# A mixer layer on eight cores: the opening in groups of four tiles, own tokens first, and weights laid out by partition

**Profiler page.** How to read it: one execution, slowest core, us unless ns; L and a number is a source line. 1 busy time by engine, 2 the same in 40 slices (tenths; PEclk the granted TensorE clock), 3 DMA queues, 4 the chain that set the end, 5 groups by cost and what they waited for, 6 DMA issues and landing times.

```text
span 1077.1 us, 26598 instructions; the slowest of 8 cores (1069.6 to 1077.1 us)
## 1 busy us (share of the span) xinstructions
PE 946.8 (88%) x9250; PEld 641.9 (60%) x9360; DVE 573.1 (53%) x1497; ACT 550.8 (51%) x830; POOL 362.8 (34%) x519
## 2 busy tenths in 40 slices
PE   1256998999989899898999889999999899999995
PEld 1245556666666666566666578888888543444462
DVE  1276447456564745655474536565565521224788
ACT  1187584865656566565657536666666511211110
POOL 2246224143322514333262112222222277623332
PEclk9998899999999999999999989999999999999998
DMA  9996130030301203030152302222255056788973
GB/s 171 211 281 127 33 55 6 12 51 2 60 2 27 35 12 50 2 60 3 26 75 27 55 2 36 36 36 37 36 74 124 6 86 110 106 179 142 183 184 146
DMA packets 58176, 78.25 MB, mean 73 GB/s; under 512 B 5568, under 2 KB 48320, under 8 KB 57792
## 3 DMA queue, kind: packets, MB, share of 16 engines
q0 software_dynamic: 42640, 38.80, 27.6%
q1 hardware_dynamic: 13536, 37.30, 10.5%
q10 hardware_dynamic: 1872, 0.44, 0.3%
HBM read 103.80 MB, written 11.53 MB: 107 GB/s over the span
## 4 chain that ended last, share of the span: by engine, by line
PE 69%; DVE 11%; issue 8%; DMA 7%; ACT 3%; POOL 1%; DVEq 0%; SPq 0%; ACTq 0%; POOLq 0%
PE PS L1533 14%; PE PS L855 12%; PE PS L1236 11%; PE PS L789 10%; PE PS L834 6%; PE PS L786 4%; PE PS L1241 4%; DMA s_wm<-w_mod 3%; PE PS L1579 3%; DMA s_XT<-xs 3%; DVE s_on L1078 2%; DMA s_WG<-wg 1%; DVE s_rs L1019 1%; ACT s_onr L1348 1%; DVE s_oa L1049 1%
## 5 line engine op out<-in xcount | busy, mean ns | idle before, releaser
L908 ACT ACTIVATE s_E<-PS 128x1024 bf16<-128x1024 f32 x304 | 298.5, 1020 | 179.1 <-PE PS L834 170.2
L855 PE MATMUL PS<-s_vS,s_E 128*128 128x129 bf16 x2176 | 171.1, 221 | 3.9 <-DVE s_oa L1049 3.8
L855 PEld LDWEIGHTS PS<-s_vS,s_E 128*128 128x128 bf16 x2176 | 133.9, 98 | 56.8 <-issue 36.7
L789 PE MATMUL PS<-s_hTa,s_WA 128*128 128x512 bf16 x520 | 141.2, 379 | 4.4 <-DVE s_hTa L608 0.9
L1131 POOL TENSOR_TENSOR s_ss<-s_ss,s_eps 128x2 f32<-128x2 f32 x48 | 9.5, 199 | 261.8 <-DVE s_o L1053 261.8
L1533 PE MATMUL PS<-s_hTa,s_WG 128*128 128x512 bf16 (+1 forms) x408 | 90.0, 372 | 5.8 <-DVE s_innT L1409 2.9
L834 PE MATMUL PS<-s_qT,s_kT 64*128 64x256 bf16 x1088 | 88.1, 273 | 3.5 <-ACT s_E L908 3.5
L1236 PE MATMUL PS<-s_WR,s_hTa 128*128 128x256 bf16 x768 | 89.9, 273 | 0.0
L1545 ACT ACTIVATE s_ta<-PS,s_bgTh 128x512 f32<-128x512 f32 (+1 forms) x26 | 17.0, 654 | 139.3 <-PE PS L1533 135.2
L1236 PEld LDWEIGHTS PS<-s_WR,s_hTa 128*128 128x128 bf16 x768 | 73.7, 98 | 7.9
L1101 POOL TENSOR_TENSOR s_rs<-s_rs,s_ropeS 128x512 f32<-128x512 f32 x48 | 60.7, 1265 | 36.3 <-DVE s_rs L1019 36.0
(11 more groups left out here) (182 smaller groups left out, 1716.5 us busy)
## 6 DMA issues: line engine op xcount, KB each, us to landing
s_WG<-wg POOLq DMA_DIRECT2D x16, 1024.0 KB, 11.5
s_XT<-xs SPq DMA_DIRECT2D x20, 512.0 KB, 12.5
s_WA<-wa POOLq DMA_DIRECT2D x8, 1024.0 KB, 12.0
s_WR<-wr POOLq DMA_DIRECT2D x8, 768.0 KB, 10.9
s_X<-xs SPq DMA_DIRECT2D x12, 512.0 KB, 7.3
y<-s_Z SPq DMA_DIRECT2D x11, 512.0 KB, 5.1
s_wm<-w_mod POOLq DMA_DIRECT2D x5, 1024.0 KB, 27.0
s_Z<-w_out SPq DMA_DIRECT2D x8, 512.0 KB, 5.2
```

The source lines that it names most:

```text
L789: ins = pe.matmul(PS[:, b, :], lhsT=W[:, x, c0:c0 + 128], rhs=hcols(t, x, a * 512, 512), start=(x == 0), stop=(x == 7))
L855: ins = pe.matmul(PS[:, 4 + qt, m * 256:m * 256 + 129], lhsT=E[:, m, j, qt * 128:(qt + 1) * 128], rhs=vap, start=(kp == 0 and j == 0 and m ...
L908: act.activation(out=t.E[gs % 3], in_=PS[:, b:b + 2, :].rearrange("p m (j q) -> p m j q", j=2), func=AF.Exp, scale=0.125).then_inc(s.ex, 1)
```

**Starting point.**

| what | value |
|---|---|
| median of three runs | 1076.9 us |
| the profiled execution: its time, its span | 1078.11 us, 1077.1 us |
| spans of the eight cores | 1069.6 to 1077.1 us |
| busy share of the span: PE, DVE, ACT, POOL | 88%, 53%, 51%, 34% |
| PE busy in 0 to 50 us, in 50 to 100 us | 10.1 us, 31.2 us |
| PE busy in 100 to 120, 120 to 140, 140 to 160 us | 14.3, 17.6, 19.3 us |
| granted clock in 0 to 80, 80 to 90, 90 to 120, 120 to 160 us | 1.00, 0.93, 0.73 to 0.74, 1.00 |
| mean busy share of the DMA engines in 10 to 80 us | 1.06 to 1.17 |
| queue of the converting loads (`w_mod`, `wa`, ...), 0 to 125 us | 9360 packets, 7.34 MB, 45.6% of 16 engines |
| queue of the plain loads (`xs`, rope tables, ...), 0 to 125 us | 4032 packets, 14.23 MB, 35.4% of 16 engines |

**Task.**

```python
mod = silu(cond) @ w_mod + b_mod
shift, scale, gate = split(mod, 3)
h = layernorm(x, 1e-6) * (1 + scale) + shift            # x: (tokens, 1024)
qa, ka, va, za, qr, kr, vr, zr = split(h @ w_in, ...)   # 8 heads of attention, 8 of retention
qa, ka = rope(qa), rope(ka)                             # latent tokens only
k_all, v_all = concat(cached context, ka), concat(cached context, va)
oa = (softmax(q1 k1^T) - lam * softmax(q2 k2^T)) v      # per head
... # RMS norm, silu(za), w_pa; retention, silu(zr), w_pr; sigmoid gates, w_out, LayerNorm
```

**Modification.**

- The opening handles groups of four tiles (512 columns) in the order 1, 2, 3, 4: the 16 latent tiles. The modulating read-out takes 512 columns at a time, 21 of the 32 blocks on ScalarE and 11 on VectorE. The tiles of group 0, the context tokens, are loaded and normalised after them, and transposed and modulated inside the attention steps of head 0 as eight small filler units (`x`), ahead of the units that need them.
- Ten projection units of head 0 instead of seven are in the opening; z 1, v 3 and qr 2 are the added ones.
- Statistics, normalisation and unit reads stand in a new fixed order; the root takes two tiles at a time. Eight tiles are normalised before `shift` and `scale` are ready.
- The input loads no longer wait for blocks of `w_mod`; the only waits left are those for a free buffer.
- The cached context is the last key pair of each group of steps instead of the first. The second head's `wa` load is issued later on the GpSimd queue.
- `w_mod`, `wa`, `wr` and `wg` are laid out by partition in memory: each partition's 8 x 512 values (8 x 384 for `wr`) are contiguous.

```diff
     d.condT = din("condT", [128, 8, 2])
-    d.wmod = din("w_mod", [D, 3 * D])
+    d.wmod = din("w_mod", [6, 128, 8, 512])
     d.bmT = din("bmT", [128, 16, 2])
     d.bgrow = din("bgrow", [128, 2, D])
-    d.wa = din("wa", [8, D, WA_COLS])
-    d.wr = din("wr", [8, D, WR_COLS])
-    d.wg = din("wg", [8, D, 512])
+    d.wa = din("wa", [8, 128, 8, WA_COLS])
+    d.wr = din("wr", [8, 128, 8, WR_COLS])
+    d.wg = din("wg", [8, 128, 8, 512])
     d.wout = din("w_out", [D, D])
...
-    t.XT = [st.alloc(f"XT{i}", [128, D]) for i in range(3)]
     sx = Arena(nc, at_QD, at_QD + 12 * KB)
-    t.XT += [sx.alloc(f"XT{i}", [128, D]) for i in range(3, 6)]
     sg = Arena(nc, at_gate, at_gate + 8 * KB)
-    t.XT += [sg.alloc(f"XT{i}", [128, D]) for i in range(6, 8)]
+    t.XT = [(sg if i in (3, 7) else st if i > 3 else sx).alloc(f"XT{i}", [128, D]) for i in range(NX)]
...
+QUADS = (1, 2, 3, 4, 0)
+BLOCK_ENGINE = ("ADADADAD", "AADAAADA", "AADAAADA", "AADAADAD")
+START_UNITS = (("z", 1), ("v", 2), ("v", 1), ("kr", 1), ("kr", 2), ("qr", 1), ("qr", 2), ("kr", 3), ("v", 3), ("kr", 4))
...
     for g in range(20):
-        if g == 2:
-            sp.wait_ge(s.wm_ld0, 16)
-        if g == 4:
-            sp.wait_ge(s.wm_ld2, 16)
+        if g == 8:
             sp.dma_start(out=t.ropeC[:, 0:1024], in_=d.ropeC[:, 0:1024]).then_inc(s.rope_ld0, 16)
             sp.dma_start(out=t.ropeS[:, 0:1024], in_=d.ropeS[:, 0:1024]).then_inc(s.rope_ld0, 16)
-        if g == 12:
+        if g == 16:
             sp.dma_start(out=t.ropeC[:, 1024:2048], in_=d.ropeC[:, 1024:2048]).then_inc(s.rope_ld1, 16)
             sp.dma_start(out=t.ropeS[:, 1024:2048], in_=d.ropeS[:, 1024:2048]).then_inc(s.rope_ld1, 16)
         if g >= NX:
-            sp.wait_ge(s.x_tr, 4 * ((g - NX) // 2 + 1))
-        sp.dma_start(out=t.XT[g % NX], in_=d.xs[g * 128:(g + 1) * 128, :]).then_inc(ld[g % NX], 16)
-    sp.wait_ge(s.x_tr, 40)
+            sp.wait_ge(s.x_tr, 8 * (g // 4 - 1))
+        row = QUADS[g // 4] * 512 + g % 4 * 128
+        sp.dma_start(out=t.XT[g % NX], in_=d.xs[row:row + 128, :]).then_inc(ld[g % NX], 16)
+    sp.wait_ge(s.u_pe, U2[0, "x", 7] + 1)
     sp.dma_start(out=t.gate_bc, in_=d.bgrow).then_inc(s.row_ld, 16)
...
     pool = nc.gpsimd
-    wv = d.wmod.rearrange("(kt p) c -> p kt c", p=128)
     wm_ld = (s.wm_ld0, s.wm_ld1, s.wm_ld2, s.wm_ld3)
     for blk in range(4):
-        pool.dma_start(out=t.wm[blk], in_=wv[:, :, blk * 512:(blk + 1) * 512]).then_inc(wm_ld[blk], 16)
+        pool.dma_start(out=t.wm[blk], in_=d.wmod[blk]).then_inc(wm_ld[blk], 16)
     load_wa(nc, d, t, s, 0)
...
+    for p in range(6):
+        root(nc, t, s, p)
+    rope(nc, t, s, 0, "kr", 1)
+    rope(nc, t, s, 0, "kr", 2)
+    root(nc, t, s, 6)
+    root(nc, t, s, 7)
+    rope(nc, t, s, 0, "qr", 1)
+    rope(nc, t, s, 0, "qr", 2)
     pool.dma_start(out=t.ckT, in_=d.ckT.rearrange("h p j -> p h j")).then_inc(s.ck_ld, 16)
     for j in range(2):
         pool.dma_start(out=t.cvb[:, j, :, 0:128],
                        in_=d.cv[j * 128:(j + 1) * 128, :].rearrange("p (h v) -> p h v", h=8)).then_inc(s.cv_ld, 16)
-    for p in range(10):
-        for g in (2 * p + 4, 2 * p + 5):
-            if g < 20:
-                root(g)
-        if p == 5:
-            load_wa(nc, d, t, s, 1)
-        for kind, a in units_behind(p):
-            if kind in ("qr", "kr"):
-                rope(nc, t, s, 0, kind, a)
+    load_wa(nc, d, t, s, 1)
+    rope(nc, t, s, 0, "kr", 3)
+    root(nc, t, s, 8)
+    rope(nc, t, s, 0, "kr", 4)
+def root(nc, t, s, p):
+    pool = nc.gpsimd
+    u = p % (NX // 2)
+    pool.wait_ge(s.ln_stat, 6 * p + 6)
+    if p >= NX // 2:
+        pool.wait_ge(s.xn, 2 * p + 2 - NX)
...
+    for g in range(4, 8):
+        norm(nc, t, s, g)
     act.wait_ge(s.modT, 2)
-    for p in range(10):
-        ci = 0 if p < 2 else 1
-        for kt in ACT_BLOCKS:
-            if kt % 2 == 0:
-                act.wait_ge(s.x_tr, 4 * p + kt // 2 + 1)
-            act.activation(out=hcols(t, kt, p * 256, 256),
-                           in_=t.PS[:, pair_bank(p, kt // 2), kt % 2 * 256:kt % 2 * 256 + 256],
-                           func=AF.Identity, scale=t.scale1T[:, kt, ci:ci + 1], bias=t.shiftT[:, kt, ci:ci + 1]).then_inc(s.hT_a, 1)
-        for g in (2 * p + 4, 2 * p + 5):
-            if g < 20:
-                norm(g)
-        for kind, a in units_behind(p):
-            if kind == "z":
-                silu_tanh(nc, t, s, 0, a)
+    act_blocks(nc, t, s, 0)
+    act_blocks(nc, t, s, 1)
+    silu_tanh(nc, t, s, 0, 1)
+    for q in (2, 3):
+        for g in range(4 * q, 4 * q + 4):
+            norm(nc, t, s, g)
+        act_blocks(nc, t, s, q)
     act.wait_ge(s.lam, 2)
     act.activation(out=t.lsum, in_=t.lsum, func=AF.Exp).then_inc(s.lam_exp, 1)
+    norm(nc, t, s, 16)
...
+def act_blocks(nc, t, s, q):
+    act = nc.scalar
+    for kt in range(8):
+        if BLOCK_ENGINE[q][kt] == "A":
+            act.wait_ge(s.x_tr, 8 * q + kt + 1)
+            act.activation(out=hcols(t, kt, QUADS[q] * 512, 512), in_=t.PS[:, (8 * q + kt) % 6, :], func=AF.Identity,
+                           scale=t.scale1T[:, kt, 1:2], bias=t.shiftT[:, kt, 1:2]).then_inc(s.hT_a, 1)
+def dve_blocks(nc, t, s, q):
+    dve = nc.vector
+    for kt in range(8):
+        if BLOCK_ENGINE[q][kt] == "D":
+            dve.wait_ge(s.x_tr, 8 * q + kt + 1)
+            dve.tensor_scalar(out=hcols(t, kt, QUADS[q] * 512, 512), in0=t.PS[:, (8 * q + kt) % 6, :],
+                              scalar1=t.scale1T[:, kt, 1:2], scalar2=t.shiftT[:, kt, 1:2],
+                              op0=ALU.mult, op1=ALU.add).then_inc(s.hT_d, 1)
...
+    def block(q, kt, pair):
+        n = 8 * q + kt
+        if n >= 6 and pair == 0:
+            wait_block(pe, s, (n - 6) // 8, (n - 6) % 8)
+        for i in (2 * pair, 2 * pair + 1):
+            ins = pe.transpose(t.PS[:, n % 6, i * 128:(i + 1) * 128], t.XT[(4 * q + i) % NX][:, kt * 128:(kt + 1) * 128], t.ident)
+        if pair:
+            ins.then_inc(s.x_tr, 1)
+    def blocks(q):
+        for pair in range(2):
+            pe.wait_ge(s.xn, 4 * q + 2 * pair + 2)
+            for kt in range(6):
+                block(q, kt, pair)
+    def rest(q):
+        for kt in (6, 7):
+            block(q, kt, 0)
+            block(q, kt, 1)
+    def unit(kind, a):
+        wait_quad(pe, s, QUADS.index(a))
+        for x in range(PARTS):
+            unit_part(nc, t, s, 0, kind, a, x)
 
     pe.wait_ge(s.id_ld, 16)
-    for k in range(4):
-        turn(0, k)
+    blocks(0)
     pe.wait_ge(s.sil, 3)
     for j in range(16):
...
     ins.then_inc(s.mod_mm, 1)
-    for k in (2, 3):
-        turn(1, k)
-    for p in range(2, 10):
-        for k in range(4):
-            turn(p, k)
-        for kind, a in units_behind(p):
-            pe.wait_ge(s.hT_a, len(ACT_BLOCKS) * 2 * (a + 1))
-            pe.wait_ge(s.hT_d, len(DVE_BLOCKS) * 2 * (a + 1))
-            for x in range(PARTS):
-                unit_part(nc, t, s, 0, kind, a, x)
+    rest(0)
+    blocks(1)
+    rest(1)
+    pe.wait_ge(s.wa_ld0, 16)
+    for kind, a in START_UNITS[0:6]:
+        unit(kind, a)
+    blocks(2)
+    rest(2)
+    for kind, a in START_UNITS[6:8]:
+        unit(kind, a)
+    blocks(3)
+    rest(3)
+    for kind, a in START_UNITS[8:10]:
+        unit(kind, a)
...
-        stats(g)
+        stats(nc, t, s, g)
     dve.wait_ge(s.id_ld, 16)
     dve.tensor_copy(out=t.identb, in_=t.ident).then_inc(s.idb, 1)
     dve.wait_ge(s.sil, 3)
     dve.tensor_copy(out=t.silB, in_=t.silT.rearrange("p k (c o) -> p k c o", o=1).to_broadcast([128, 8, 2, 128])).then_inc(s.silB, 1)
+    for g in range(4, 8):
+        stats(nc, t, s, g)
...
+    dve_blocks(nc, t, s, 0)
+    dve_blocks(nc, t, s, 1)
+    stats(nc, t, s, 8)
+    stats(nc, t, s, 9)
+    unit_read(nc, t, s, 0, "z", 1)
+    unit_read(nc, t, s, 0, "v", 2)
+    stats(nc, t, s, 10)
+    stats(nc, t, s, 11)
+    unit_read(nc, t, s, 0, "v", 1)
+    unit_read(nc, t, s, 0, "kr", 1)
+    stats(nc, t, s, 12)
+    unit_read(nc, t, s, 0, "kr", 2)
+    stats(nc, t, s, 13)
+    stats(nc, t, s, 14)
+    stats(nc, t, s, 15)
+    unit_read(nc, t, s, 0, "qr", 1)
+    dve_blocks(nc, t, s, 2)
+    unit_read(nc, t, s, 0, "qr", 2)
+    unit_read(nc, t, s, 0, "kr", 3)
+    dve_blocks(nc, t, s, 3)
+    stats(nc, t, s, 16)
+    stats(nc, t, s, 17)
+    for kind, a in START_UNITS[8:10]:
+        unit_read(nc, t, s, 0, kind, a)
...
+FIRST_OWN = (("z", 2), ("v", 4)) + tuple(("x", kt) for kt in range(8)) + (("k", 0), ("q", 0), ("v", 0), ("z", 0))
...
+STATS_AT = {0: 18, 1: 19}
+ROOT_AT = {1: 9}
+NORM_AT = {2: 18, 3: 19}
...
-    if kp == 0:
+    if kp == 8:
         return t.ckT[:, h, j * 128:(j + 1) * 128], t.cvb[:, j, h, 0:129]
-    c = 4 + (kp - 1) * 2 + j
+    c = 4 + kp * 2 + j
     return t.kT[i][:, c * 128:(c + 1) * 128], t.vS[i][:, c, 0:129]
...
+    if kind == "x":
+        for i4 in (2 * x, 2 * x + 1):
+            ins = pe.transpose(PS[:, b, i4 * 128:(i4 + 1) * 128], t.XT[i4][:, a * 128:(a + 1) * 128], t.ident)
```

(100 more changed lines are left out.)

55 lines of the change are left out of this document (18 added, 37 removed).

**Outcome.** Change in run time: -0.21%.

The kernel takes 1075.6 us against 1078.1 us before (medians, 20 runs each). The ratio of the undisturbed runs is 0.9979, with a 95% interval of 0.9970 to 0.9989: 0.2% faster, 2.5 us, where 21 us were forecast. The 1078.1 us are the same kernel as the 1076.9 us above, measured again beside the new one.

The account below looks back on a forecast made before the run. The prediction took the opening to be bound by DMA and attention by TensorE. Scores 22 us earlier, plus 2 us less attention work, minus 3 us of stalls, gave 21 us: 1056 us, range 1046 to 1067 us.

Parts of the forecast that it names:

- The direction: Whole kernel: faster by over 1% at chance 0.80, within 1% 0.17, slower by over 1% 0.03.
- the middle of the opening: Opening, from the parameters at 48 us to first scores near 88 us: units, transposes and waits on TensorE.
- ten units 19.5 us: Opening, TensorE from 48 us: ten units of about 1.95 us each, 19.5 us.
- 104 transposes 12.4 us: Opening, TensorE from 48 us: about 104 transposes at 1.91 us for 16, 12.4 us.
- waits 8 us: Opening, TensorE: waits for the read-outs and for tiles 8 to 15, put at 8 us.
- the parameters at 46 to 50 us: Opening: `shift` and `scale` stay at 46 to 50 us; input tiles share DMA with `w_mod`, but rope tables come later.
- the new layout worth zero to 3 us: Opening, DMA loads: the new layout may shorten the converting packets, counted as zero to 3 us.
- the eight tile loads against `w_mod` alone: Opening, DMA: eight input tiles share engines with `w_mod`; the strongest contrary case had them delay it by 12 us.
- 2 us less work: Attention stage: loses three units (5.9 us) and gains 32 transposes (3.8 us), 2 us less.
- 3 us of new stalls in head 0: Attention stage, head 0: new stalls where v 4, z 2 and the context blocks now come may cost 3 us.
- The first scores: End of the opening: scores begin near 88 us instead of 110.2 us, 22 us earlier.

**Why the prediction was wrong.**

The main cause: `shift` and `scale`, the parameters that every modulation waits for, came at 58.1 us instead of the 48 us of the forecast, since the loads that they wait for share the DMA engines packet by packet with longer ones. Here `scale` means the start of the VectorE instruction that makes it, and an exp is one of the 304 softmax steps of the attention stage on ScalarE. Times within a kernel are medians over the eight cores of its profile.

**What was right, in part by luck.** The direction, and the middle of the opening: 40 us were forecast from the parameters to the first scores (ten units 19.5 us, 104 transposes 12.4 us, waits 8 us), and it was 98.3 - 58.1 = 40.2 us, against 62.9 us before. The new order of the work behind the parameters does what it was credited with: 23 us less. The sum is that close because two of its terms missed in opposite ways. On the slowest core the units took 19.6 us, but the transposes about 16 us and not 12.4 us, and TensorE was idle for about 5 us and not 8 us.

**The step that failed first: the parameters at 46 to 50 us, because the rope tables are loaded later, with the new layout worth zero to 3 us.** `scale` came at 58.1 us. The forecast weighed the eight tile loads against `w_mod` alone and did not count the 13 small constants. `w_mod` itself did better than forecast: its last block landed at 39.8 us instead of 46.5 us. But the queues are served by packets: in 10 us of the kernel after three queues moved 175, 176 and 176 packets, one each in turn. The layout by partition made `w_mod`'s packets eight times as long, 8 KB instead of 1 KB, 719 ns instead of 107 ns; the constants then landed at 57 us instead of 23 us, and `scale` waits for them. The start of `scale` in the four combinations:

| | old layout | layout by partition |
|---|---|---|
| old opening | 47.0 us | 62.8 us |
| new opening | 53.3 us | 58.1 us |

The layout alone, in the old opening, made the kernel 0.95% slower (0.79 to 1.11%). The new opening with the old layout was 0.47% faster (0.26 to 0.68%), not the 2% of the forecast: there the eight tile loads, with packets of 4096 B against `w_mod`'s 1024 B, take the engines from `w_mod`, whose last block lands at 51.6 us instead of 46.5 us. So in either layout the loads that the opening waits for are not those that get the bytes. Of the 10 us by which `scale` missed the forecast 48 us, 5.3 us are there with the old layout too (the tile loads delay `w_mod`). In the new layout the same 5.3 us have another reason: the fourth tile, whose transposes stand ahead of the `w_mod` matmuls in TensorE's order, is normalised only at 47.0 us (VectorE waited for its load until 40.1 us on the slowest core), and the matmuls end at 53.3 us. The other 4.8 us are the constants.

**A term left out: from first scores to first exp.** It took 0.7 us before and 4.9 us after, since ScalarE's order has two normalisations of context tiles, still waiting for statistics, ahead of the first exp. With these moved behind the third and fourth exp, and nothing else changed, the first exp came 4.6 us earlier and the kernel took 1072.4 us (ratio 0.9951).

**A term mis-sized: the attention stage, forecast as 2 us less work and 3 us of new stalls in head 0.** The sum was +1 us; the stage took 7.7 us more (507.8 instead of 500.1 us), 3.9 us of it in head 0, 2.8 us in head 1. The context blocks as filler need eight reads by VectorE through two banks, in the steps where VectorE also has the decay terms of the retention (small instructions that prepare its decay factors) and the closing of a group of steps; TensorE idled 3.95 us for one such read. With the decay terms 14 steps later, the old layout and the normalisations moved, the stage took 503.6 us and the kernel 1066.6 us (ratio 0.9883, 0.9849 to 0.9917). Most of that gain came in head 1 (3.9 us), at whose start three larger decay instructions of VectorE had stood, and not in head 0 (0.8 us). What the decay terms give without the moved normalisations, and how the remaining 3.5 us divide between the reads and the changed order of the units, no run separates.

**The sum.** Forecast gain 21 us. The first scores came 11.6 us earlier and not 22 us: 10.4 us less. Another 4.2 us are lost ahead of the first exp and 6.7 us in the attention stage. That leaves -0.3 us, and the median core's last exp stands at +0.3 us. The largest term is the late parameters. What is shown by a run of its own is the layout: as the sole addition to the kernel before, it moved `scale` from 47.0 to 62.8 us and cost 10 us.

**Where the 2.5 us come from.** They are not a gain of the opening, and the forecast has no term for them. The median core's span did not change (1073.2 us before, 1073.5 us after); the slowest core's fell from 1077.1 to 1075.3 us. In the output stage TensorE waits for the weight `wg`, one of the loads with the new layout, for 2.4 us or more on two of eight cores before, and for 0.33 us at most after. Over all profiles waits of over 1.2 us for it are on 9 of 24 cores with the old layout and on none of 40 with the new one. This is also why putting the old layout back brought the last exp 6.1 us forward (604.9 instead of 611.0 us) but the time only 2.8 us: on three cores it had 2.2 to 3.0 us of this wait again.

**What stays open.** Whether the new opening is faster with the old layout than with the new one is not settled by the times: the intervals of the two ratios to the kernel before (0.9932 to 0.9974 and 0.9970 to 0.9989) still touch. A kernel that keeps the layout and issues the constants ahead of `w_mod`, or lets `scale` wait for the one constant it reads, was not run; nor was one with the old layout for `w_mod` and the new one for `wg`, which the two effects suggest.

**What to carry to other kernels.**

When several queues are busy, count packets, not bytes. Each queue here got one packet per turn, so lengthening the rows of one load slowed every queue with short packets, and a load of 64 KB became the last to land. The same layout helped in the output stage, where nothing small was waited for. Before starting loads earlier or changing the layout of weights, name the transfer that the stage waits for last and ask what the others' packet lengths do to its turn. When work moves into a later stage as filler, price the engine that must read its result and what stands ahead of it in that engine's order, not the matmuls alone. Where the time is that of the slowest core, look at the median core too: a gain or a loss can be that of a few cores.

**What the runs showed of the hardware.**

- Three queues active on the same engines moved nearly equal numbers of packets in 10 us: 175, 176 and 176 in the kernel after, with packets of 719 ns in one of them, and 568, 570 and 571 in the new opening with the old layout. The turn took 0.91 us and 0.28 us. With the new layout in the old opening it was 189, 189 and 192.
- Issuing a load can hold up the engine that issues it. Issuing the 13 constants took ScalarE until 25.05 us in the kernel after instead of 10.33 us before; the last issue instruction took 7.0 us instead of 0.70 us, so the engine's first computation came 15 us late, ahead of any wait for data. That the queue was full is the likely reading; the trace does not show how full it was:

```profile
25.05 1.28 ACT L504 ACT_TABLE_LOAD   x1 [25.05 <-issue]
```

- The granted clock of TensorE fell to the lower of its two levels (1.2 GHz of 2.4) on some cores while it had little to do in the opening, and not on others with the same work. In the run with the new layout alone in the kernel before, six of eight cores had it from 39 to 42 us on, for 34 to 38 us; from 20 to 40 us TensorE had been busy 5.2 and 5.3 us on the two cores shown. Two cores of that run (us, PE, PEld, DVE, ACT and POOL busy, granted clock, DMA share, GB/s), first the slowest core, with it, and then one without:

```profile
40.00:60.00 20.00, 3.70 (x72) 3.52 (x72) 2.75 (x5) 1.24 (x1) 4.78 (x7) 0.53 1.02 251
60.00:80.00 20.00, 5.61 (x24) 4.71 (x24) 9.36 (x25) 10.22 (x17) 4.38 (x16) 0.53 0.72 164
```

```profile
40.00:60.00 20.00, 3.71 (x72) 3.53 (x72) 2.63 (x5) 1.24 (x1) 4.79 (x7) 1.00 1.08 264
60.00:80.00 20.00, 7.78 (x40) 6.42 (x40) 14.68 (x36) 15.10 (x24) 6.61 (x24) 1.00 0.76 202
```

Their spans were 1087.1 and 1079.5 us. The slower core of the two was also behind in its loads, so how much of the 7.6 us is the clock's is not shown. In the kernel before one core had the lower level from 26 to 74 us and came to its first exp at 109.9 us, where the median was 110.6 us: there it cost nothing.
